# An encoder layer with expert mixing on one core: the first tile of each sequence gathered beside its own routing, and the next head's scores ahead of the last mix

**Profiler page.** The page is one execution under the profiler, slowest core; times in us unless marked ns, Lnnn a source line. Parts: engine busy times, 40 slices in busy tenths (PEclk is TensorE's granted clock), DMA queues, the critical chain, the costliest instruction groups (busy, mean ns, idle before and its releaser), DMA issues.

```text
span 4996.7 us, 37990 instructions
## 1 busy us (share of the span) xinstructions
PE 3496.4 (70%) x9014; PEld 1620.9 (32%) x9014; DVE 2886.6 (58%) x6434; ACT 1022.6 (20%) x2280; POOL 2670.9 (53%) x2857
## 2 busy tenths in 40 slices
PE   8999998976576677767379525325667776767676
PEld 2445553433233333333224212212222222222222
DVE  1342113028889998888888889994444444344433
ACT  1343231010033333333111011101111111111111
POOL 0000000000077767888878885327777777777776
PEclk9999998998787777877679757667888888888888
DMA  7222221231298889999989997539999999999998
GB/s 258 58 57 57 60 60 43 67 115 39 60 343 313 312 302 320 347 348 357 316 309 364 364 342 254 190 125 325 337 340 344 335 338 347 336 339 336 348 332 306
DMA packets 475547, 1267.42 MB, mean 254 GB/s; under 512 B 56729, under 2 KB 186169, under 8 KB 473121
## 3 DMA queue, kind: packets, MB, share of 16 engines
q0 software_dynamic: 298016, 1084.36, 59.6%
q1 hardware_dynamic: 175680, 176.51, 11.4%
q10 hardware_dynamic: 1728, 5.24, 0.3%
HBM read 1251.11 MB, written 14.84 MB: 253 GB/s over the span
## 4 chain that ended last, share of the span: by engine, by line
POOL 35%; issue 24%; DVE 22%; PE 15%; DMA 2%; ACT 2%; POOLq 1%; DVEq 0%; SPq 0%; ACTq 0%
POOL vrows L627 18%; POOL urows L615 12%; DVE vsum L1345 5%; PE bank_pv L680 4%; PE bank_pa L680 4%; DVE urows L1306 3%; POOL pad_p L594 2%; POOL experts_now L608 2%; PE bank_xv L680 1%; PE bank_xa L680 1%; DVE region L1510 1%; DMA vrows<-in_expert_v,experts_now 1%; DVE region L1682 1%; DVE region L1694 1%; DVE region L1684 1%
## 5 line engine op out<-in xcount | busy, mean ns | idle before, releaser
L1306 DVE CUSTOM_DVE_ANT_0 urows<-urows,h_tile 128x1024 f32<-128x1024 f32 x1024 | 1238.7, 1225 | 961.3 <-DMA urows<-in_expert_u,experts_now 943.7
L627 POOL DMA_INDIRECT vrows<-in_expert_v,experts_now x1024 | 1220.4, 1192 | 273.1 <-issue 239.7
L615 POOL DMA_INDIRECT urows<-in_expert_u,experts_now x1024 | 1100.3, 1074 | 319.1 <-issue 318.4
L680 PE MATMUL bank_pa<-hT,w 128*128 128x512 f32 x1792 | 853.2, 632 | 206.5 <-DMA w<-in_w_query 138.8
L603 POOL DMA_DIRECT2D experts_tile<-experts x8 | 5.0, 630 | 1422.7 <-DMA shares<-share 1422.7
L701 PE MATMUL bank_s<-vrows,vdiag 128*128 128x512 f32 x1024 | 554.9, 704 | 236.7 <-DMA vrows<-in_expert_v,experts_now 214.8
L1345 DVE SCALAR_TENSOR_TENSOR vsum<-vrows,weights,vsum 128x1024 f32<-128x1024 f32 x512 | 658.8, 1287 | 80.7 <-DMA vrows<-in_expert_v,experts_now 67.7
L680 PEld LDWEIGHTS bank_pa<-hT,w 128*128 128x128 f32 x1792 | 358.2, 204 | 670.7 <-issue 596.7
L701 PE MATMUL bank_o<-vrows,vdiag 128*128 128x512 f32 x512 | 322.6, 717 | 311.2 <-DMA vrows<-in_expert_v,experts_now 300.1
L701 PEld LDWEIGHTS bank_s<-vrows,vdiag 128*128 128x128 f32 x1024 | 226.1, 227 | 565.5 <-issue 432.0
L1035 ACT ACTIVATE vdiag<-ident,weights 128x128 f32<-128x128 f32 x512 | 166.5, 391 | 1152.7 <-DVE weights L1323 1113.9
(11 more groups left out here) (255 smaller groups left out, 3628.9 us busy)
## 6 DMA issues: line engine op xcount, KB each, us to landing
w<-in_w_heads SPq DMA_DIRECT2D x120, 512.0 KB, 6.7
w<-in_w_merge SPq DMA_DIRECT2D x48, 512.0 KB, 4.0
w<-in_w_query SPq DMA_DIRECT2D x32, 576.0 KB, 4.9
urows<-in_expert_u,experts_now POOLq DMA_INDIRECT x1024, 6.1
vrows<-in_expert_v,experts_now POOLq DMA_INDIRECT x1024, 6.3
urows<-in_w_ada SPq DMA_DIRECT2D x8, 1536.0 KB, 7.7
vrows<-in_w_ada SPq DMA_DIRECT2D x8, 1536.0 KB, 8.6
w<-in_w_out SPq DMA_DIRECT2D x16, 512.0 KB, 6.8
```

What stands on the lines that cost most here:

```text
L615: pool.indirect_dma_start(out=urows[:, h * GS + k, :], out_offset=None, in_=ins["expert_u"], in_offset=bass.IndirectOffsetOnAxis(ap=now[:, ...
L627: pool.indirect_dma_start(out=vrows[:, h * GS + k, :], out_offset=None, in_=ins["expert_v"], in_offset=bass.IndirectOffsetOnAxis(ap=now[:, ...
L680: mm = pe.matmul(out, lhsT(c), rhs(c), start=(c == 0), stop=(c == n - 1))
L1306: dve.tensor_tensor_reduce(urows[:, j, :], urows[:, j, :], h2_tile[:, b, :], 1.0, 0.0, ALU.mult, ALU.add, dots[:, p, k:k + 1]).then_inc(u_ ...
```

**Timings so far.**

| | us |
|---|---|
| three timed runs | 4982.26, 4993.8, 5000.55; median 4993.8 |
| the profiled execution, its time | 4998.55 |
| the profiled execution, its span | 4996.7 |
| busy in the span: PE, DVE, POOL, ACT | 3496.4, 2886.6, 2670.9, 1022.6 |
| mean granted clock of TensorE | 0.833 |

**Computes.**

```python
def chunk(xc):                                  # 128 tokens
    q = (xc @ w_query).reshape(TOK_CHUNK, PEER_HEADS, 2, PEER_HALF)
    s1 = jnp.einsum('thd,hkd->thk', q[:, :, 0], sub_keys_1, ...)
    s2 = jnp.einsum('thd,hkd->thk', q[:, :, 1], sub_keys_2, ...)
    v1, i1 = lax.top_k(s1, PEER_TOPK)
    v2, i2 = lax.top_k(s2, PEER_TOPK)
    ...
    u = jnp.take(expert_u, experts, axis=0)
    vv = jnp.take(expert_v, experts, axis=0)
    a = jax.nn.gelu(jnp.einsum('td,thkd->thk', xc, u, ...), approximate=False) * g
    return jnp.einsum('thk,thkd->td', a.astype(vv.dtype), vv, ...)
```

**Patch.** Tile 0 of each sequence is gathered beside that sequence's own routing. DVE writes each head's list and shares for tile 0 directly into `experts` and `shares` and tells POOL by the semaphore `listed`. POOL gathers a head's four groups once its list is there, and loads only h2 for this tile. `RouteHooks` puts four groups into each routed head, at four places: ahead of the top-k of either score, ahead of the stairs, and behind the gaps. They run `OVER` = 6 groups late: the first six places belong to the last six groups of the tile before (sequence 1 only, summed on DVE), and the own tile's last six groups follow the routing (`rest`). The own tile is summed on PE, into banks O and XV. So sequence 1's attention holds tiles 1 to 3 of sequence 0, at 24 places in the differential heads (three a head), 44 in the dilated ones, 4 in the merge, 12 in the gates, 4 in the output product and 2 in norm and staging. `gather_alone` has three tiles. On PE the query products of the next routed head go ahead of this head's sums. The norm of sequence 1's input, which stood ahead of sequence 0's routing, now stands behind its last head. In the differential heads the next head's first scores, maxima and exponentials go ahead of the last tile's mix. The loops of the gates and the output product are written out where they hold hooks.

The core of the diff:

```diff
+    @staticmethod
+    def of_head(turn, j, k):
+        return (3 * turn - 5, k + 1) if j else (3 * turn - 3, k)
...
+class RouteHooks:
+    def of_slot(self, i, b, k):
+        if isinstance(i, int) and i == 0:
+            if 4 * b + k < OVER:
+                return self.before, 0, GPT - OVER + 4 * b + k, self.tile - 1
+            return self.own, 0, 4 * b + k - OVER, self.tile
+        return self.own, 4 * i + 2 * b - OVER // 2, k, self.tile
...
+    def rest(self):
+        for n in range(GPT - OVER, GPT):
+            self.own.front(0, n, self.tile)
+            self.own.back(0, n, self.tile)
+        self.own.end(self.tile)
...
@@ POOL
                 for j in range(2):
                     pool.wait_ge(stage_out[j], 16 * NT * (s + 1))
-                    pool.wait_ge(record_out[j], 16 * HEADS * (s + 1))
-                tile_loads(NT * s)
...
+                pool.dma_start(h2_tile[:, tile % 2, :], h2_d[tile]).then_inc(tile_in[tile % 2], 16)
+                pool.wait_ge(listed, HEADS * s + 1)
+                gather_u(tile, 0, 0)
...
+                with pool.Fori(1, HEADS - 1) as head:
+                    for r in range(3):
+                        gather_u(tile, head, r + 1)
+                        gather_v(tile, head, r)
+                    pool.wait_ge(listed, head + (HEADS * s + 2))
+                    gather_u(tile, head, 4)
+                    gather_v(tile, head, 3)
...
@@ PE, differential heads
                         if tile + 2 < NT:
                             scores(tile + 2, j)
+                        elif not last:
+                            pe.wait_ge(PV.emptied, used[PV].n)
+                            scores(tile + 2 - NT, 1 - j)
...
-                    if not last:
-                        first_scores(1 - j)
@@ PE, routing
+                for i in head_pairs(pe, t, {**IN4, PA: 2, XA: 2, S[0]: 2, S[1]: 2}, last=False):
+                    for b in range(2):
+                        final = isinstance(i, int) and 2 * i + b == HEADS - 1
+                        for j in range(2):
+                            if not final:
+                                query(1 - b, j)
+                            hook.back_from_begin(i, b, j)
+                            if not final:
+                                key_scores(1 - b, j)
+                        for k in range(2, 4):
+                            hook.back_from_begin(i, b, k)
                 if s + 1 < SEQS:
                     squares_sum(s + 1, 0)
+                hook.rest()
@@ ACT, routing
+                        beside_route.front(i, b, 3)
+                        act.wait_ge(gap_ready, t["rec"].n + 1)
+                        t["rec"].up()
+                        act.activation(gexp, gap, ACT.Exp).then_inc(gap_exped, 1)
+                        if not final:
+                            empty(XA, qhalf[1])
+                        beside_route.back(i, b, 3)
@@ DVE, differential heads
                         if tile + 1 < NT:
                             unit_max(tile + 1, j)
+                        elif not last:
+                            dve.wait_ge(z_in[1 - j], turn * 16 + s * Z_PER_SEQ)
+                            unit_max(0, 1 - j)
...
@@ DVE, routing
                         for j in range(2):
-                            hook.front(i * 2, 16 + 2 * b + j, 3)
-                            hook.back(i * 2, 16 + 2 * b + j, 3)
-                        for j in range(2):
+                            beside_route.front(i, b, j)
+                            beside_route.back(i, b, j)
...
+                        dve.tensor_copy(experts[:, 0, ds((2 * i + b) * K16, K16)], expert_f[:, 0:K16])\
+                            .then_inc(listed, 1)
...
+                if s + 1 < SEQS:
+                    dve.wait_ge(x_in, 16 * (s + 2))
+                    normalise(oaT, oaT)
...
+                beside_route.rest()
```

More of the change, by code:

```diff
@@ L121, in key_tiles, with rounds, head_pairs @@
     return range(max(tile - 1, 0), min(tile + 2, NT))
[L124 to L129, removed]
+def rounds(written_out, eng, count, tallies, per_turn):
+    if written_out:
+        yield from range(count)
+    else:
+        with turns(eng, count, tallies, per_turn) as i:
+            yield i
+def head_pairs(eng, tallies, per_turn, last=True):
+    yield 0
+    with turns(eng, HEADS // 2 - (1 if last else 2), tallies, per_turn) as i:
+        yield i + 1
+    if not last:
+        yield HEADS // 2 - 1
 def heads_of_attention(eng, tallies, per_turn, head):
@@ L684, in product, with gather_begin @@
                 used[bank].up()
[L687 to L688 removed]
+            def gather_begin(tile, b):
+                for bank in sum_banks(tile):
                     pe.wait_ge(bank.emptied, used[bank].n)
@@ L954, in attend, with query, key_scores @@
                             used[bank].up()
+                hook = RouteHooks(None, gather(NT * s), s)
+                def query(b, j):
+                    bank = (PA, XA)[j]
+                    chunk_landed(2 * b + j)
+                    pe.wait_ge(bank.emptied, used[bank].n)
+                    product(bank, lambda c: w[:, 2 * b + j, c * P:(c + 1) * P], lambda c: hT[:, c, :], C,
+                            first=(j == 0))
+                def key_scores(b, j):
+                    pe.wait_ge((PA, XA)[j].emptied, used[(PA, XA)[j]].n)
+                    pe.wait_ge(S[j].emptied, used[S[j]].n)
+                    for tile in range(NT):
+                        mm = pe.matmul(S[j][:, tile * P:(tile + 1) * P], qhalf[j][:, tile * P:(tile + 1) * P],
+                                       w[:, 2 * b + j, C * P:(C + 1) * P], start=True, stop=True)
+                        if (j, tile) == (1, 0):
+                            mm.then_inc(chunk_begun, 1)
+                    mm.then_inc(S[j].filled, 1)
+                    used[S[j]].up()
@@ L1360, in gather_end @@
                 dve.wait_ge(gate2_in, (s + 1) * 16)
-                for half, bank in enumerate(SUMS[b]):
+                for half, bank in enumerate(sum_banks(tile)):
                     dve.wait_ge(bank.filled, used[bank].n + 1)
```

364 lines of the change are left out of this document (196 added, 168 removed).

**Predicted.** Supply of gathered rows by POOL and DMA was taken as the bound. Terms +237 -61 -4 -10 -32 -53 -293 sum to -216, so 4783 for the profiled execution and a forecast of 4778 us, range 4700 to 4880.

**Effect.** The kernel now needs 3.6% less time.

The changed kernel takes **4810.9 us** (median of 4 runs, 4810.1 to 4819.3) against 4994.8 for the kernel before (4 runs beside it): a ratio of 0.9639, 95% interval 0.9618 to 0.966, so 3.6% faster. Forecast: 4778. The profiled execution took 4811.6 us, 28 more than the sum worked out for one.

What follows compares the result with a forecast made beforehand.

Steps and rivals of the forecast that it cites:

- The pole and its filling: Whole program: supply of gathered rows is the long pole, idle in sequence 0's routing; filling that makes routed heads 52 us.
- Rival 1: Routed heads: gathering and routing take turns, 76.4 us a head instead of 52, 5071 us in all; chance 0.04.
- rival 2: Routed heads: PE paces them, its sum 53.7 us plus a wait giving 58 a head, 4850 us in all; chance 0.15.
- rival 4: Routed heads and head boundary: supply faster than thought, 46.5 us a head and a boundary that gains, about 4675; chance 0.07.
- rival 5: Routed heads: POOL's list wait comes late, rows gathered only in the last third, near 70 us a head, 4990; chance 0.03.
- The reason given for 52: Routed heads: POOL needs 12.6 us a group, 50.3 a head; with 1.7 for the wake-up, 52 us.
- the rule weighed: POOL beside routing: port lockout by VectorE weighed; concluded fences stretch (577 against 241 ns) and gather issues don't.
- the 1.7 for the wake-up: Routed heads: 1.7 us a head added for POOL's wake-up, within the 52 taken.
- The heads of sequence 0: Sequence 0's attention: PE has 8.6 us idle in 5 heads, so the new order gives at most 12; taken as -4.
- Heads of sequence 1: Sequence 1's differential heads: three places instead of four, -7.6 us a head, -61 in all, to 53 a head.
- Rival 3: Sequence 1's attention: heads don't shrink (+46), output product and staging keep half their gain (+40), about 4865 us; chance 0.09.
- The start of sequence 1's routing with the first lone tile: Sequence 1's routing through its first tile: 521 us instead of 814, -293, with the first list after 74.

**Why the prediction was right, and where not.**

- **The pole and its filling: right.** Lists stand 52.1 us apart in the steady heads of both sequences, as forecast; the rest of sequence 0's tile took 83.5 (85 forecast). Rival 1 (76 a head, 70 to decide) fell, rival 2 (PE paces) by the run with half the sums, rival 4 (46.5 a head) by the 52.1 and by sequence 0's longer heads, rival 5 by POOL's rows.
- **The reason given for 52 was half right.** That POOL's issuing is the limit holds: each run in which POOL's work in a head as a whole shrank brought the lists closer, while half of PE's sums or fewer bytes by themselves did not. But the step "So fences stretch and issues don't", in the rule weighed, failed. The 1.137 and 1.065 us that the sum used were already stretched, by dot products beside them; 0.95 is the undisturbed price. The lone stage had shown it, too, as 1.212 for v against 0.967 for u, which I read as no sign of it. That the total survived is in part luck. The durations came from a stretch with dot products beside it, as here, but the terms moved against each other: v's issues took 1.183 for 1.065, some 1.9 us more a head, the fences 0.444 for 0.58, some 1.1 less, and of the 1.7 for the wake-up little shows, as POOL's gathers waited 1.5 us for lists in all six heads.
- **The heads of sequence 0: the step that missed.** "In sequence 0 PE has 8.6 idle in 5 heads, so the new order gives at most 12; I take -4": measured +13.9, the wrong sign. It looked at what moved ahead and not at what was then queued behind it: the mix, behind maxima whose scores PE forms later. Nor did it have a term for the clock, which had been 1.00 there and whose fall behind the new wait made most of the loss. The run with the old order puts both back, at 35.0 a head.
- **Heads of sequence 1: right in size**, 53.5 against 53, and the stage 54 less (61 forecast). The split was not known ahead: 6.1 of a head's 7.2 us are the place taken out, 1.1 the order. Rival 3 fell.
- **Terms off in size.** The start of sequence 1's routing with the first lone tile took 534.3 for 521: 10.6 of it ahead of the first list (84.6 for 74), the Gelu's place on ACT and the late slabs, which the run that moves both gave back. Sequence 0's start took 21.7 for 14. Norm and staging took 56.3 for 48, as DVE waited 10.2 us there for the stores of two staged tiles, beside gathers that sequence 0's staging didn't have; that was read from the trace and not tried. The dilated pairs gained 14.6 where 0 was taken. The gain lies in the first pair, 142.1 us from the last head's output for 158.4: before, a tile's end and the next one's first dot products stood there by themselves. This, too, was only read from the trace. Gates, output product and lone tiles came within 2, 1 and 7 us.
- Together: routing of sequence 0 +4.9, heads +17.9 and +7, dilated -14.6, gates -1.7, output product -0.8, staging +8.3, routing of sequence 1 +13.3, lone tiles -6.6: +28, the distance between the sum and the measured execution.

**What to carry to other kernels.**

When a step is moved ahead, ask first whether its input is there: a wait taken early in an in-order queue makes everything behind it late, and here that, with the lower clock behind the wait, ate the whole gain of the new order. A price taken from a trace is a price beside certain neighbours; compare the same instruction in two stages, and its shortest with its mean, before you call it fixed. If GpSimd's issuing is the pace, look at the operands of the vector work beside it: one operand moved to PSUM brought 3.3% of the time, where the whole change brought 3.6.

**What was not expected of the hardware.**

A gather of 128 rows by POOL takes 0.94 to 0.98 us to issue undisturbed, and 1.71 beside a dot product with two inputs in SBUF in the stretch below (at most 1.99 in that tile). The timeline of the changed kernel in a lone tile shows both, with the dot products:

```profile
3705.75 1.22 DVE L1436 CUSTOM_DVE_ANT_0 urows<-urows,h_tile 128x1024 f32<-128x1024 f32 x1 [0.71 <-DMA urows<-in_expert_u,experts_now]
3706.08 1.71 POOL L698 DMA_INDIRECT vrows<-in_expert_v,experts_now  x1 [0.30 <-issue]
3707.16 1.28 DVE L1436 CUSTOM_DVE_ANT_0 urows<-urows,h_tile 128x1024 f32<-128x1024 f32 x1 [0.18 <-DMA urows<-in_expert_u,experts_now]
...
3712.00 0.94 POOL L686 DMA_INDIRECT urows<-in_expert_u,experts_now  x1 [0.30 <-issue]
```

The top-k work of the routing didn't do it: beside all of it, with the dot products alone cut short, issues stayed at 0.97. Rows of half the bytes cost as much to issue as whole ones (1.186 us, the line below from the run with half rows, for 1.183). And the DMA engines, which stood at 340 GB/s in the lone stage as if at their limit with a share of 0.93, gave 382 once POOL was quicker.

```profile
L701 POOL DMA_INDIRECT vrows<-in_expert_v,experts_now x97 | 115.1, 1186 | 25.9 <-issue 21.6 <-DVE experts_tile L1893 1.2
```
